# Nine waits moved at the joints of a two-layer transformer step

**Trace summary.** How to read it: one execution, slowest core, us unless ns; L and a number is a source line. 1 busy time by engine, 2 the same in 40 slices (tenths; PEclk the granted TensorE clock), 3 DMA queues, 4 the chain that set the end, 5 groups by cost and what they waited for, 6 DMA issues and landing times.

```text
span 3215.7 us, 45526 instructions
## 1 busy us (share of the span) xinstructions
PE 3126.3 (97%) x16409; PEld 2707.3 (84%) x16409; DVE 2149.1 (67%) x3021; ACT 1104.2 (34%) x1498; POOL 204.6 (6%) x223
## 2 busy tenths in 40 slices
PE   7999998999999999999999999899999999999999
PEld 2687656889898998989989986688989899898997
DVE  2367665798988989989877887575636553433335
ACT  2122333533232332323344234353333233232333
POOL 0020132100000000000001303210000000000000
PEclk9999999999999999999999999999999999999999
DMA  9775574466667766676654331334545544434343
GB/s 349 274 229 183 200 267 159 132 225 218 207 218 233 232 219 206 216 236 232 217 192 147 112 115 53 113 124 149 171 141 171 171 137 124 131 125 130 125 127 140
DMA packets 380411, 574.86 MB, mean 179 GB/s; under 512 B 17880, under 2 KB 194768, under 8 KB 378864
## 3 DMA queue, kind: packets, MB, share of 16 engines
q1 hardware_dynamic: 376640, 560.02, 53.3%
q10 hardware_dynamic: 2288, 8.78, 0.7%
q0 software_dynamic: 1344, 4.33, 0.4%
HBM read 569.32 MB, written 3.74 MB: 178 GB/s over the span
## 4 chain that ended last, share of the span: by engine, by line
PE 82%; DVE 8%; issue 5%; DMA 3%; ACT 2%; POOL 0%; SPq 0%; DVEq 0%; ACTq 0%; POOLq 0%
PE ps L1544 40%; PE ps L1553 35%; DVE ada_sums L996 2%; DMA ada_raw<-in_w_ada_dram 2%; DVE w_lo L959 1%; PE ps L1650 1%; PE ps L1673 1%; PE ps L1735 1%; PE ps L1861 1%; PE ps L1849 1%; PE ps L1835 1%; PE ps L1822 1%; DVE x L1061 1%; DMA raw<-in_w_in_dram 0%; ACT w_hi L641 0%
## 5 line engine op out<-in xcount | busy, mean ns | idle before, releaser
L959 DVE TENSOR_TENSOR w_lo<-raw,w_hi 128x1024 fp32r<-128x1024 f32 x660 | 809.1, 1231 | 726.3 <-ACT w_hi L641 691.1
L641 ACT ACTIVATE w_hi<-raw 128x1024 fp32r<-128x1024 f32 x660 | 697.4, 1058 | 1458.7 <-PE ps L1553 759.5
L1544 PE MATMUL ps<-h_hi,w_hi 128*128 128x384 f32 x2752 | 927.0, 337 | 4.5 <-DVE h_lo L1103 1.9
L1544 PE MATMUL ps<-h_hi,w_lo 128*128 128x384 f32 x2752 | 922.2, 335 | 0.0
L1544 PE MATMUL ps<-h_lo,w_hi 128*128 128x384 f32 x2752 | 922.2, 335 | 0.0
L1553 PE MATMUL ps<-w_hi,hid_hi 128*128 128x512 f32 x1500 | 586.7, 391 | 5.7 <-DVE facc L1466 5.7
L1553 PE MATMUL ps<-w_lo,hid_hi 128*128 128x512 f32 x1500 | 585.0, 390 | 0.0
L1553 PE MATMUL ps<-w_hi,hid_lo 128*128 128x512 f32 x1500 | 585.0, 390 | 0.0
L996 DVE SCALAR_TENSOR_TENSOR ada_sums<-ada_raw,cond_all,ada_sums 128x512 f32<-128x512 f32 x840 | 575.1, 745 | 0.0
L1544 PEld LDWEIGHTS ps<-h_hi,w_hi 128*128 128x128 f32 x2752 | 518.4, 188 | 24.3 <-issue 16.7
L1544 PEld LDWEIGHTS ps<-h_lo,w_hi 128*128 128x128 f32 x2752 | 518.4, 188 | 1.1
(11 more groups left out here) (229 smaller groups left out, 2107.6 us busy)
## 6 DMA issues: line engine op xcount, KB each, us to landing
raw<-in_w_mlp_dram SPq DMA_DIRECT2D x512, 512.0 KB, 3.9
ada_raw<-in_w_ada_dram SPq DMA_DIRECT2D x360, 512.0 KB, 4.7
raw<-in_w_in_dram SPq DMA_DIRECT2D x96, 512.0 KB, 5.1
raw<-in_w_out_dram SPq DMA_DIRECT2D x64, 512.0 KB, 3.8
ada_aside<-in_w_ada_dram SPq DMA_DIRECT2D x24, 512.0 KB, 10.5
out_dram<-x SPq DMA_DIRECT2D x6, 512.0 KB, 2.6
x<-in_x_sample_dram SPq DMA_DIRECT2D x1, 2048.0 KB, 10.2
pw_w<-in_w_conv_pw_dram POOLq DMA_DIRECT2D x2, 1024.0 KB, 7.1
```

What stands on the lines that cost most here:

```text
L641: nc.scalar.activation(dst[:, j % 4, :, :], raw[:, j % 4, :, :], ACT.Copy).then_inc(hi_ready, 1)
L959: nc.vector.tensor_tensor(low[:, j % 4, :, :], raw[:, j % 4, :, :], high[:, j % 4, :, :].bitcast(F32), ALU.subtract).then_inc(lo_ready, 1)
L1544: last = nc.tensor.matmul(ps[:, 2 * pair + t, 0:TOK], w[:, j % 4, k, P * t:P * t + P], v[:, kt + k, :], start=begin and k == 0 and i == 0, ...
```

**Timings so far.**

| what | value |
|---|---|
| profiled execution: own time, span | 3218.05 us, 3215.7 us |
| TensorE (PE) busy | 3126.3 us, 97% |
| VectorE (DVE) busy | 2149.1 us, 67% |
| ScalarE (ACT) busy | 1104.2 us, 34% |
| GpSimd (POOL) busy | 204.6 us, 6% |
| weight split on DVE, L959 | 660 times, mean 1231 ns |
| chain that ended last | PE 82%, DVE 8%, issue 5%, DMA 3%, ACT 2% |

**Computes.**

```python
h = rms_norm(x, g_pre1) * (1 + sc1) + sh1          # sc, sh, g: silu(cond) @ w_ada + b_ada
z = h @ w_in                                        # q, k, v, pool, conv inputs
mix = concat([attention(q, k, v), pool(z), conv(z)]) @ w_out
x = x + g1 * rms_norm(mix, g_post1)
h = rms_norm(x, g_pre2) * (1 + sc2) + sh2
f = square(relu(h @ w_mlp1)) @ w_mlp2
x = x + g2 * rms_norm(f, g_post2)
```

**Modification.** It does nine things. (1) VectorE waits for the cleared `facc` at the first addition into it, no longer ahead of the MLP. (2) The splits of the next stage's first three units stand before the additions of the third output quarter instead of at the head of `close_stage`; the counters are skewed by three for that. (3) In the closings, the turn of the second latent group stands beside the first, and the filler matmuls are four of 128 columns instead of five of 512. (4) The fourth split follows the second group's remainder. (5) GpSimd's first remainder of the context waits until the three diagonals are made. (6) Three units of the attention channels' output projection are cut in pieces into steps 22 to 25. (7) In layer 0 each modulation block's transfers go half a block later, behind weight units. (8) In layer 1 the late modulation turn moves into the next block. (9) In the last input block, the last split is put off behind the copy-out and other work.

```diff
 (SyncE)
-                for j in range(8):
-                    load_unit(j, q, part(w, layer, 512 * (j % 4), col + UC * (j // 4)))
-                    if ada is not None:
-                        load_ada(ada[0], ada[1], j // 4, j % 4)
+                for j in range(8):
+                    load_unit(j, q, part(w, layer, 512 * (j % 4), col + UC * (j // 4)))
+                    if ada is not None and j >= 4:
+                        load_ada(0, ada, 0, j % 4)
+                    elif ada is not None and not first_ada:
+                        load_ada(0, ada - 2, 1, j)
...
 (GpSimd, ctx_lows)
+                    if g == 0:
+                        pool.wait_ge(xn_ready, 3 * p)
...
 (ScalarE, last_quads; the three splits leave close_stage)
+                        if n == 2 and j == 3 and r < 2 * DEPTH - 1:
+                            for i in range(3):
+                                act.wait_ge(unit_used, 4 * (q0 + 2) + i + 1)
+                                w_high(i, q0 + 4)
...
 (ScalarE, last input block)
-                eight_units(quad(layer, Q_IN + 10), two_out(4), before={3: center_squares, 5: ln_root, 6: silu_gate})
+                def last_out():
+                    copy_out(1, 6)
+                    silu_gate()
+
+                eight_units(quad(layer, Q_IN + 10), {3: lambda: copy_out(0, 4), 7: last_out}, 7, {3: center_squares, 5: ln_root})
...
+                w_high(7, quad(layer, Q_IN + 11))
...
 (VectorE, close_stage)
-                for j in range(3):
-                    w_low(j, q)
                 add_f(r, 3, 0, before)
...
                 modulate_lat(p, 1, *how)
+                low_lat(p, 1)
                 w_low(3, q)
-                low_lat(p, 1)
...
 (VectorE, third output quarter; likewise in the last MLP chunk)
                         if j == 3:
+                            if n == 2:
+                                early_units(q + 2)
                             for t in range(TT):
                                 add_f(2 * layer, n, t, first_half)
...
 (VectorE, MLP)
                 def add_acc(ch, n, t):
+                    if n == 0 and t == 0:
+                        dve.wait_ge(facc_zero, layer + 1)
...
-                dve.wait_ge(facc_zero, layer + 1)
                 for lo, hi in PARTS:
...
 (TensorE, turn_x)
-                keep_warm(FILL[0], BANK_ADA)
                 pe.wait_ge(xn_ready, 3 * (p - 1) + 2)
                 turn_lat(1, 0)
-                keep_warm(FILL[1], BANK_ADA)
+                turn_lat(1, 1)
+                keep_warm(FILL, LAT_BANKS[0][0])
                 pe.wait_ge(xn_ready, 3 * (p - 1) + 3)
                 turn_lat(2, 0).then_inc(xt_ready, 1)
+                turn_lat(2, 1).then_inc(xt_ready, 1)
...
 (TensorE, layer 1's input)
-                    turn_sums(wide_before(0, 4, 3, 2), 1)
...
+                    two_blocks(quad(layer, Q_IN + 4), blk(layer, B_IN + 4), after={1: lambda: turn_sums(wide_before(0, 4, 3, 2), 1)})
...
 (TensorE, attention; the output stage then begins at unit 3, which waits for all heads)
+                def out_piece(c):
+                    j, t = divmod(c - 48, TT)
+                    q = quad(layer, Q_OUT + 4)
+                    if t == 0:
+                        pe.wait_ge(lo_ready, 4 * q + (j + 1))
+                        pe.wait_ge(o_done, done + 6 * (j + 1))
...
+                    last = unit_tok(j, q, 2 * j, h_hi, h_lo, t, j == 0, False)
...
+                    if i < LAST + 2:
+                        if i >= LAST:
+                            any_piece(2 * i + AHEAD)
+                        any_piece(2 * i + 1 + AHEAD)
...
+                    if i == LAST + 1:
+                        any_piece(2 * i + 2 + AHEAD)
```

More of the change, by code:

```diff
@@ L85 @@
 LATE_TURNS = 8
+TAIL_SKEW = 3
 WIDE_BLOCKS = ({0: ((0, 20, 1), (1, 0, 2), (1, 1, 2)), 4: ((1, 8, 3), (1, 9, 3), (1, 10, 3))},
@@ L135 @@
 LAT_BANKS = ((0, 1), (2, 7), (4, 5), (6, 3))
-FILL = (1, 4)
+FILL = 4
 LATE_BLOCK = 19
@@ L386, in _, with load_unit @@
         def _(sp):
-            def load_unit(j, q, src, wait=True):
-                if wait:
-                    sp.wait_ge(lo_ready, 4 * q + j - 3)
+            def load_unit(j, q, src, skew=0):
+                sp.wait_ge(lo_ready, 4 * q + (j - 3 + skew))
                 sp.dma_start(raw[:, j % 4, :, :], src).then_inc(raw_landed[j % 4], 16)
@@ L421, in part, with load_blocks @@
                 return w[layer, bass.ds(row, 512), bass.ds(col, UC)].rearrange("(k p) n -> p k n", p=P)
-            def load_blocks(layer, w, q, col, ada):
+            def load_blocks(layer, w, q, col, ada, first_ada=False):
                 for j in range(8):
                     load_unit(j, q, part(w, layer, 512 * (j % 4), col + UC * (j // 4)))
-                    if ada is not None:
-                        load_ada(ada[0], ada[1], j // 4, j % 4)
+                    if ada is not None and j >= 4:
+                        load_ada(0, ada, 0, j % 4)
+                    elif ada is not None and not first_ada:
+                        load_ada(0, ada - 2, 1, j)
             for g, w in enumerate((c_ctx, c[0])):
@@ L452, in _ @@
                 if first:
-                    load_blocks(0, w_in, 2, CA0 * P + 2 * UC, (0, ADA_CU))
+                    load_blocks(0, w_in, 2, CA0 * P + 2 * UC, ADA_CU, True)
                 else:
@@ L456, in _ @@
                         for u in range(8):
-                            load_unit(u, quad(layer, Q_IN) + 2 * b, part(w_in, layer, 512 * (u % 4), CA0 * P + 2 * b * UC + UC * (u // 4)))
+                            load_unit(u, quad(layer, Q_IN) + 2 * b, part(w_in, layer, 512 * (u % 4), CA0 * P + 2 * b * UC + UC * (u // 4)),
+                                      TAIL_SKEW if b == 0 and u == 3 else 0)
                             if u % 2 == 0:
@@ L460, in _ @@
                 for k, tile in enumerate((PU0, K0)):
-                    load_blocks(layer, w_in, quad(layer, Q_IN + 4) + k * 2, tile * P, (0, ADA_QKV + k * 2) if first else None)
+                    load_blocks(layer, w_in, quad(layer, Q_IN + 4) + k * 2, tile * P, ADA_QKV + k * 2 if first else None)
                 with sp.Fori(0, 2) as i:
                     load_blocks(layer, w_in, quad(layer, Q_IN + 8) + i * 2, i * 2 * UC,
-                                (0, ADA_QKV + 4 + i * 2) if first else None)
+                                i * 2 + (ADA_QKV + 4) if first else None)
                 def load_out(i, half, j):
@@ L483, in _ @@
                         load_out(0, 0, j)
+                        load_ada(0, ADA_QKV + 6, 1, j)
                     with sp.Fori(0, 3) as i:
@@ L503, in load_chunk @@
                             if k < 4:
-                                load_unit(j, q, part(w_mlp1, layer, 512 * j, i * (CHUNK * P) + (lo * CHUNK * P + UC * k)))
+                                load_unit(j, q, part(w_mlp1, layer, 512 * j, i * (CHUNK * P) + (lo * CHUNK * P + UC * k)),
+                                          TAIL_SKEW if first_chunk and k == 0 and j == 3 else 0)
                             else:
@@ L741, in close_stage @@
                 p, how = r + 1, (layer, k, shift)
-                for j in range(3):
-                    act.wait_ge(unit_used, 4 * (q - 1) + j + 1)
-                    w_high(j, q + 1)
                 nc.scalar.activation(root_seed[:, :], ones[:, 0:1], ACT.Sqrt)
@@ L953, in _, with w_low, early_units @@
                 nc.vector.memset(row_sum[:, i // 2, i % 2:i % 2 + 1], 0.0).then_inc(acc_added, 1)
-            def w_low(j, q, spare=False):
+            def w_low(j, q, spare=False, skew=0):
                 high, low = (e_hi, e_lo) if spare else (w_hi, w_lo)
-                dve.wait_ge(hi_ready, 4 * q + (j + 1))
+                dve.wait_ge(hi_ready, 4 * q + (j + 1 + skew))
                 nc.vector.tensor_tensor(low[:, j % 4, :, :], raw[:, j % 4, :, :], high[:, j % 4, :, :].bitcast(F32),
                                         ALU.subtract).then_inc(lo_ready, 1)
+            def early_units(q):
+                for j in range(3):
+                    w_low(j, q, False, -1)
             def batch_copy(batch):
@@ L1234, in _ @@
                     chain.n = late0 + 24
-                if not first:
-                    block_mods(TURNS + LATE_TURNS, 1, 0, 1, 4 * LATE_BLOCK)
                 dve.wait_ge(sig_ready, layer + 1)
@@ L1267, in _ @@
                     after = {j: [lambda c=c: tap(c) for c in taps_at(8 * i + j)] for j in range(8)}
-                    eight_units(quad(layer, Q_IN + 4) + i * 2, None, after)
+                    late = {3: [lambda: block_mods(TURNS + LATE_TURNS, 1, 0, 1, 4 * LATE_BLOCK)]}
+                    eight_units(quad(layer, Q_IN + 4) + i * 2, late if i == 0 and not first else None, after)
                 def pool_means():
@@ L1351, in _ @@
                     before[j] = list(before.get(j, [])) + [f]
-                after[7] = list(after[7]) + [pool_low, copy_cached_keys, rope_keys, copy_keys]
```

(66 more changed lines are left out.)

**After the run.** Run time went down by 1.6%.

The kernel after takes 3165.95 us (median of four runs, 3160.78 to 3167.55) against 3216.11 us before: a ratio of 0.9841, with a 95% interval of 0.9824 to 0.9858. That is 50 us less.

The account below looks back on a forecast made before the run. TensorE, busy 97% of the span, was the bound, so only joints between stages could pay. Terms of 10, 10.5, 4, 5.5 and 3 us summed to 33; 28 came off 3216.4, giving 3188 us, range 3171 to 3204.

Parts of the forecast that it names:

- discount: Whole kernel: some waits will only move to the next dependency, so 28 us is taken off instead of 33.
- The end of the input projection: Weights first: the modulation matmul waits 4.1 us once, on a VectorE held up behind late weights; 3 us counted.
- Ends of attention: End of attention, both layers: moved output units fill idle time and slow clock, some 15 us; net 10 us.
- the last head's path: End of attention: nothing then covers the last head's copy, rounding and remainder; estimated cost 2.5 us a layer.
- Closings: Three closings: earlier splits gain near 1.6 us, reordering and early turn save a 2.13 us VectorE wait; 3.5 us each, 10.5.
- wait of 2.13 us: Closings: VectorE stands 2.13 us before the fourth split, next remainder queued behind; reordering and the early turn should save it.
- Cleared sums and late turn: First MLP chunks and turned sums: TensorE regains about 4 us in layer 0; 5.5 us counted from layer 1's two waits.
- layer 1's two waits for turned sums: Layer 1: 7.2 us together, one from the delay by GpSimd's clearing, the other from the late turn; 5.5 us counted.
- The way to a slower time: At every joint: early splits and exposed last head stall VectorE and TensorE until the clock falls; about 3226 us; slower 0.03.

Follow-up runs that it names:

- two other runs: Two kernels after with one part undone each: VectorE's wait for cleared sums back ahead of the MLP, 3171.53 us; late modulation turn back at its block's end, 3170.92 us.

**Why the forecast of 3188 us was too high.**

The main cause of the 50 us is that TensorE no longer waits, and no longer runs at a lowered clock, at most of the joints between stages. By equal stretches of the two traces the ends of attention gave 16.2 us, the three closings 13.2, the end of layer 0's input projection 12.3, layer 1's input with the late turn 6.0, and the first MLP chunks, where VectorE had waited for the cleared sums, 4.5: 52 us of the 53 between the traces. Put back one at a time, the three output units behind the heads' last steps cost about 16 us, the closings 10, the modulation transfers 9, the wait for the cleared sums 4 and the late turn 3.5; the last two lie within the noise.

The forecast was 28 us. Its direction and all its places were right; its sizes were not. Of the 24 us that it lacks against the stretches, 9.3 are at the end of the input projection, 6.2 at the ends of attention, 5 in its discount, 2.7 in the closings and 1.0 in the rest.

**The end of the input projection was the step that failed.** The forecast said that the modulation matmul waits 4.1 us once, on a VectorE held up behind late weights, and counted 3 us. The cause was rightly named, but it was priced by one wait, where the stretch of 71.22 us had 9.6 us of idle time, a second wait of 3.7 us for the convolution among it, and 3.7 us lost to a clock of 0.95. Nearly all of it hung on one round: a freed modulation slot, the weight transfer queued behind (6.11 us), rounding, split, convolution, TensorE. With the modulation transfers alone put back behind each weight unit the stretch took 69.78 us against 58.91, and the kernel took 3176.77 us at a ratio of 0.9870 in place of 0.9841. The stretch gave 12.3 us, so this one term was 9 us short; 10.9 us of it are shown to be the transfers', and the remaining 1.4 us were not tried alone.

**Ends of attention.** The forecast took 15.3 us of idle time and clock from two windows and then took off 2.5 us a layer for the last head's path, net 10 us. The gain was 16.2 us; with the units put back behind the heads' last steps the kernel took about 16 us more. The mechanism was right, and two sizes were off. The exposed path cost 1.3 us a layer and not 2.5, an estimate that came from no row, and layer 0's window began too late to hold the earlier waits of 1.7 and 1.9 us.

**Closings.** 3.5 us each were counted, from the early splits and the wait of 2.13 us; 4.4 us each were measured. Counted from the first turn, the third diagonal of the first closing is done 2.3 us sooner, and from there to h's last remainder 2.1 us went. The forecast left out that VectorE's instructions can run slow while GpSimd works: the third diagonal takes 0.29 us, not 1.16, when GpSimd's first remainder waits for it. These 0.9 us a closing are the size of what the forecast lacked, though GpSimd's wait was not tried alone. With the early splits, the early turn, the later fourth split and GpSimd's wait all undone, the three closings took 27.8 us again and the kernel about 10 us more.

**Cleared sums and late turn.** The forecast counted 4 us for layer 0's first chunk, and 5.5 us for layer 1's two waits for turned sums. The sum came out near (10.5 us), the reading did not, so that is luck. In layer 0 VectorE's wait of 5.62 us went and only 1.4 us were won, since VectorE started into GpSimd's clearing and its first two modulation products took 4.98 us in place of 0.88; TensorE's wait there for the added sums stayed at 3.6 us (3.7 before). With the clearing all but left out the products took 0.87 us, that wait fell to at most 0.3 us, and the kernel took about 8 us less. The Trainium skill, page "SBUF — State Buffer", section "Who interferes with whom", says that a VectorE instruction such as `tensor_scalar`, in a mode that uses both port pairs, and a GpSimd instruction block each other, the one issued second standing still. This trace agrees: the products are `tensor_scalar`, and they end 0.7 us after the clearing (594.98 to 600.22 us), while the split just before them, a `tensor_tensor`, took its usual 1.22 us.

In layer 1's input the late turn's wait of 3.4 us went, and some 2.6 us of busy time more by the clock, which was 0.90 for the 30 us behind that wait before and 1.00 after. With the turn alone put back that stretch was 5.2 us longer and the kernel 3.5 us slower, which is within the noise. Of the 3.2 us that layer 1's first MLP chunk gave, 1.6 are clock, and part of that may be chance: in two other runs the clock was 0.95 there, one of them with the same wait of 2.7 us.

**The discount.** Five microseconds were taken off because some waits would move to the next dependency. That is seen in layer 0's first chunk, where the wait for the clearing came back as slow products. Elsewhere the clock worked the other way. The forecast counted the clock for the ends of attention alone, but TensorE also ran below full clock at the end of the input projection (0.95), behind the late turn (0.97 over 102.7 us) and in layer 1's first chunk (0.97); all three show 1.00 after. Layer 0's first chunk stays at 0.97.

The way to a slower time, with TensorE stalled at every joint until its clock falls, did not occur: at the ends of attention it ran at 1.00, and of the exposed last head 1.3 us a layer are left.

**What to carry to other kernels.**

Price a joint by its whole stretch, idle time and lost clock together, over equal work; one line of the list of waits is only a part. Where a chain runs through a transfer, look at what stands ahead of it in its issuing queue: a transfer that waits for a slot holds all behind it, needed sooner or not. A wait that goes is won only if what starts earlier does not run into the very work it waited for.

**What the runs showed of the hardware.**

Short waits cost TensorE twice. Behind the waits of 1.1 to 2.0 us at the end of attention the output matmuls started 0.43 us apart, and 0.23 us once the clock was back. The Trainium skill, page "TensorE: Matmul & The Clock Gate", section "What's actually happening", says that the throttled state is the default and activity releases it; the traces agree, with a granted clock of 0.86 over that stretch and 1.00 with the waits filled.

What a wait costs by the clock is not the same each time. Behind a wait of 2.7 us in layer 1's first MLP chunk the clock was 1.00 in the kernel after and 0.95 with the late turn put back, and the same matmuls took 56.99 us in the one and 59.68 us in the other.

GpSimd's clearing of 6144 columns takes 5.24 us, and two VectorE products that start in it take 4.98 us in place of 0.88, whereas a split that runs into it takes its usual 1.22 us. With GpSimd's remainders the one that starts second is the slow one. With the closings put back as before, GpSimd's started at 588.45 us and VectorE's at 588.96, which took 2.31 us in place of 1.22. In the kernel after VectorE's started first, at 582.54 us, and took 1.23 us; GpSimd's, from 583.17 us, took 1.73 us, where its first one took 1.27.
